# First 512 tokens projected weight by weight, rotary tables without decay, one convolution group a tile

### Which function is being tuned?

```python
mod = silu(c) @ ada_w + ada_b
shift_m, scale_m, gate_m, shift_f, scale_f, gate_f = split(mod, 6)
h = x * (1 + scale_m) + shift_m
z = h @ w_in                     # 3584 columns: cg, xin, bg, q, k, v, g of 512 each
y_conv = bg * conv3(cg * xin)    # causal, three taps
q = rotary(q); k = rotary(k) * 128 ** -0.5
# retention, 4 heads of 128, chunks of 128 tokens, decay exp(log_g * distance):
#   scores = q k^T * decay inside a chunk, plus q times the state carried over chunks
y_ret = silu(g) * groupnorm(retention(q, k, v))   # per head, epsilon 1e-5
x = layernorm(2 ** 0.25 * x + gate_m * (concat(y_conv, y_ret) @ w_out))
h = x * (1 + scale_f) + shift_f
x = layernorm(2 ** 0.25 * x + gate_f * ((silu(h @ w_gate) * (h @ w_up)) @ w_down))
```

### What was edited?

The q, k, v and g projections of the first four tiles move out of the loop: for each of the w_in blocks 3 to 6, TensorE projects all four tiles as soon as that block has landed (banks of PSUM in turn), and the second token block's 8 transposes follow. The loop begins at n = 1; its iterations 1 to 3 have no projections, and each iteration 1 to 11 has one convolution group (two at n = 10). The ada blocks keep a single buffer: block n is asked for by GpSimd near the end of its iteration n, after the state update, and TensorE uses it as the second fill item of iteration n+1. The rotary tables lose the decay (192 columns a tile rather than 1536, four tiles in a load); the decay of k goes into the copy of v, and that of q into the epsilon of the group norm. The gating of the retention output and the scaling of the state move from VectorE to GpSimd. x of the second block is asked for when w_in block 4 has landed, the gate biases after it; the folding of w_out starts one iteration earlier.

```diff
-    x(1, 1, 0, 4)
-    F[1].append(("ada", 0))
-    x(2, 1, 4, 8)
-    F[2].append(("ada", 1))
-    conv(2, 1, 0)
-    conv(3, 1, 1)
...
+    for n in range(1, 12):
+        if n in (2, 3, 4, 5):
+            x(n, 2, (0, 2, 5, 6)[n - 2], (2, 5, 6, 8)[n - 2])
+        if n in (8, 9):
+            x(n, 3, 4 * (n - 8), 4 * (n - 7))
+        first, last = (n + 3, n + 4) if n < 10 else (13, 15) if n == 10 else (15, 16)
+        for i in range(first, last):
+            conv(n, i // 4, i % 4)
+        if n <= 8:
+            F[n].insert(1, ("ada", n - 1))
...
-    gL4 = A.alloc([4], F32)
+    dec = A.alloc([12], F32)
+    gL4, vdec, eps4 = dec[:, 0:4], dec[:, 4:8], dec[:, 8:12]
...
-    adab = [A.alloc([8, 512], BF16, at=at) for at in (G0, Y0 + 24576, Y0 + 8192, Y0 + 16384)]
...
+    qk_t = [A.alloc([1024], BF16, at=Y0 + 16384 + 2048 * i) for i in range(4)] + [qk_tm[n % 2] for n in range(4, NT)]
+    v_t = [A.alloc([512], BF16, at=G0 + 8192 + 1024 * i) for i in range(4)] + [v_tm[n % 2] for n in range(4, NT)]
+    sg_t = [A.alloc([512], F32, at=Y0 + 24576 + 2048 * i) for i in range(4)] + [sg[n % 2] for n in range(4, NT)]
...
+            def proj_first(t, j, bk):
+
+                for kc in range(8):
+                    ins = e.matmul(ps[bk], lhsT=hT[0][:, kc, t * 128:(t + 1) * 128], rhs=win[:, 3 + j, kc, :],
+                                   start=(kc == 0), stop=(kc == 7))
...
+            e.wait_ge(d_win[3], 16)
+            for t in range(4):
+                e.wait_ge(s["dve_u"], t + 1)
+                proj_first(t, 0, 4 + t).then_inc(s["pe_qk"], 1)
+            e.wait_ge(d_win[4], 16)
+            for t in range(4):
+                e.wait_ge(s["dve_yc"], t + 1)
+                proj_first(t, 1, t).then_inc(s["pe_qk"], 1)
+            e.wait_ge(d_win[5], 16)
+            for t in range(4):
+                e.wait_ge(s["dve_rb"], t + 1)
+                proj_first(t, 2, 4 + t).then_inc(s["pe_vg"], 1)
+            e.wait_ge(d_win[6], 16)
+            for t in range(4):
+                e.wait_ge(s["dve_rb"], 4 + t + 1)
+                proj_first(t, 3, t).then_inc(s["pe_vg"], 1)
+            e.wait_ge(s["d_x"], 128)
+            for dc in range(8):
+                if dc < 4:
+                    e.wait_ge(s["act_v"], dc + 1)
+                else:
+                    e.wait_ge(s["act_sg"], dc - 3)
+                x_group(dc, (dc + 4) % 8)
...
-                    e.wait_ge(d_ada[j % 2], 16 * (j // 2 + 2))
+                    e.wait_ge(d_ada[0], 16 * (j + 2))
...
+                if n < 4:
+                    fill(FILL[n][0])
+                elif n < NT:
+                    e.wait_ge(s["act_h"], 8 * (n // 4) + 4)
+                    e.wait_ge(s["dve_rb"], 2 * n)
+                    proj_tok(n, 0, s["pe_qk"])
...
+            def v_evac(n, bk):
+                for h in range(4):
+                    hs = slice(h * 128, (h + 1) * 128)
+                    ins = e.activation(out=v_t[n][:, hs], in_=ps[bk][:, hs], func=AF.Copy, scale=vdec[:, h:h + 1])
+                ins.then_inc(s["act_v"], 1)
+
+            e.wait_ge(s["d_mask"], 48)
+            for t in range(4):
+                e.wait_ge(s["pe_vg"], t + 1)
+                v_evac(t, 4 + t)
+            for t in range(4):
+                e.wait_ge(s["pe_vg"], 4 + t + 1)
+                e.activation(out=sg_t[t], in_=ps[t], func=AF.Silu).then_inc(s["act_sg"], 1)
+            for dc in range(8):
+                h_evac(8 + dc, (dc + 4) % 8)
...
+            def rotate(r, n, bk):
+
+                tab = rope[(n // 4) % 2][:, n % 4, :]
+                src = ps[bk].rearrange("p (h t f) -> p h t f", h=4, t=2)
+                ctab = tab[:, 0:64].unsqueeze(1).unsqueeze(1).to_broadcast([128, 4, 2, 64])
+                stab = tab[:, 64:192].rearrange("p (t f) -> p t f", t=2).unsqueeze(1).to_broadcast([128, 4, 2, 64])
+                e.wait_ge(s["pe_qk"], r + 1)
+                e.wait_ge(d_rope[(n // 4) % 2], 16 * (n // 8 + 1))
+                if r >= 2:
+                    e.wait_ge(s["pl_qk"], r - 1)
+                e.tensor_tensor(out=rA[r % 2], in0=src, in1=ctab, op=ALU.mult)
+                e.tensor_tensor(out=rB[r % 2], in0=src[:, :, ::-1, :], in1=stab, op=ALU.mult).then_inc(s["dve_rb"], 1)
+
+            for t in range(4):
+                rotate(t, t, 4 + t)
+            for t in range(4):
+                rotate(4 + t, t, t)
...
-                if n >= 2:
-                    e.wait_ge(s["act_rn"], 4 * (n - 1))
-                    e.wait_ge(s["pe_try"], n - 2)
-                    e.tensor_tensor(out=yret, in0=rn.rearrange("p a b -> p (a b)"), in1=sg[n % 2],
-                                    op=ALU.mult).then_inc(s["dve_yret"], 1)
+                if 4 <= n < NT:
+                    rotate(2 * n, n, 0)
+                    rotate(2 * n + 1, n, 1)
...
-                    e.wait_ge(s["dve_u32a"], n)
-                    e.tensor_tensor(out=U32, in0=U32, in1=gL4.unsqueeze(2).to_broadcast([128, 4, 128]), op=ALU.mult).then_inc(s["dve_u32"], 1)
...
-            for j in range(2):
-                e.wait_ge(s["pe_ada"], 4)
-                ada_load(j, ADA_LATER[j])
+            e.wait_ge(s["pe_ada"], 4)
+            ada_load(0, ADA_LATER[0])
             e.wait_ge(s["pl_c"], 1)
+
+            def qk_add(r, n, c0):
+                e.wait_ge(s["dve_rb"], r + 1)
+                e.tensor_tensor(out=qk_t[n][:, c0:c0 + 512], in0=rA[r % 2].rearrange("p a b c -> p (a b c)"),
+                                in1=rB[r % 2].rearrange("p a b c -> p (a b c)"), op=ALU.add).then_inc(s["pl_qk"], 1)
+
+            for t in range(4):
+                qk_add(t, t, 0)
+            for t in range(4):
+                qk_add(4 + t, t, 512)
...
-                    e.tensor_scalar(out=ve, in0=mv[:, :, 1], scalar1=LN_EPS, scalar2=None, op0=ALU.add).then_inc(s["pl_ve"], 1)
+                    e.tensor_tensor(out=ve, in0=mv[:, :, 1], in1=eps4, op=ALU.add).then_inc(s["pl_ve"], 1)
                     e.wait_ge(s["pl_ve"], n - 1)
                     e.wait_ge(s["act_rn"], 4 * (n - 2))
                     e.tensor_tensor(out=rstd, in0=ve, in1=mhalf, op=ALU.pow).then_inc(s["pl_rstd"], 1)
-                if n < NT:
-                    for qi in range(2):
-                        e.wait_ge(s["dve_rb"], 2 * n + qi + 1)
-                        e.tensor_tensor(out=qk_tm[n % 2][:, qi * 512:(qi + 1) * 512], in0=rA[qi].rearrange("p a b c -> p (a b c)"),
-                                        in1=rB[qi].rearrange("p a b c -> p (a b c)"), op=ALU.add).then_inc(s["pl_qk"], 1)
-                if 2 <= n < 8:
-                    e.wait_ge(s["pe_ada"], 4 + n - 1)
-                    ada_load(n % 2, ADA_LATER[n])
-                if 5 <= n < 13:
-                    kc = n - 5
+                    e.wait_ge(s["act_rn"], 4 * (n - 1))
+                    e.wait_ge(s["pe_try"], n - 2)
+                    e.tensor_tensor(out=yret, in0=rn.rearrange("p a b -> p (a b)"), in1=sg_t[n - 2],
+                                    op=ALU.mult).then_inc(s["pl_yret"], 1)
+                if 4 <= n < NT:
+                    qk_add(2 * n, n, 0)
+                    qk_add(2 * n + 1, n, 512)
+                if 4 <= n < 12:
+                    kc = n - 4
                     e.wait_ge(s["d_wst"], 16 * (kc + 1))
                     e.wait_ge(s["dve_ada"], 2)
                     e.tensor_tensor(out=wout[:, kc, :], in0=wstage, in1=G_m, op=ALU.mult).then_inc(s["pl_wout"], 1)
+                if n < NT:
+                    e.wait_ge(s["dve_u32a"], n)
+                    e.tensor_tensor(out=U32, in0=U32, in1=gL4.unsqueeze(2).to_broadcast([128, 4, 128]), op=ALU.mult).then_inc(s["pl_u32"], 1)
+                if n < 8:
+                    e.wait_ge(s["pe_ada"], 4 + n)
+                    ada_load(0, ADA_LATER[n])
...
+            e.dma_start(out=rope[0].rearrange("p a b -> p (a b)"), in_=rope_d[0]).then_inc(d_rope[0], 16)
+            e.wait_ge(s["pe_x"], 8)
+            e.wait_ge(d_win[4], 16)
+            x_load(1)
+            e.dma_start(out=rope[1].rearrange("p a b -> p (a b)"), in_=rope_d[1]).then_inc(d_rope[1], 16)
+            e.dma_start(out=G_m, in_=adabg_d[0:1, :].partition_broadcast(128)[:, 0, :]).then_inc(s["d_gates"], 16)
+            e.dma_start(out=G_f, in_=adabg_d[1:2, :].partition_broadcast(128)[:, 0, :]).then_inc(s["d_gates"], 16)
             e.dma_start(out=lnT[:, 0:8], in_=ln1gT_d).then_inc(s["d_lnT"], 16)
             e.dma_start(out=lnT[:, 8:16], in_=ln1bT_d).then_inc(s["d_lnT"], 16)
-            e.dma_start(out=G_m, in_=adabg_d[0:1, :].partition_broadcast(128)[:, 0, :]).then_inc(s["d_gates"], 16)
-            e.dma_start(out=G_f, in_=adabg_d[1:2, :].partition_broadcast(128)[:, 0, :]).then_inc(s["d_gates"], 16)
-            for n in range(NT):
-                if n == 0:
-                    e.wait_ge(s["pe_qk"], 1)
-                    x_load(1)
-                if n + 1 < NT:
-                    e.wait_ge(s["dve_rb"], 2 * n + 2)
```

(122 more changed lines are left out.)

42 lines of the change are left out of this document (3 added, 39 removed).

### Where does the old version spend its time?

The page is one execution under the profiler, slowest core; times in us unless marked ns, Lnnn a source line. Parts: engine busy times, 40 slices in busy tenths (PEclk is TensorE's granted clock), DMA queues, the critical chain, the costliest instruction groups (busy, mean ns, idle before and its releaser), DMA issues.

```text
span 955.8 us, 12598 instructions; the slowest of 8 cores (949.1 to 955.8 us)
## 1 busy us (share of the span) xinstructions
PE 806.3 (84%) x4248; PEld 391.4 (41%) x4248; DVE 442.1 (46%) x793; ACT 218.5 (23%) x342; POOL 309.6 (32%) x286
## 2 busy tenths in 40 slices
PE   2084789889889789669999999999999999987980
PEld 2031344544544344434444444444444444433330
DVE  0034145556566576436556974311224422456365
ACT  1020232432442143541334110011110011122112
POOL 4001122244342353112244620043210065277456
PEclk9578799999999999789999999999999999999886
DMA  9999955486333177115759970085450099587823
GB/s 187 176 159 179 199 127 117 99 212 135 97 111 98 57 156 133 44 45 80 97 80 159 143 104 1 1 155 65 69 65 0 1 134 120 49 125 122 118 61 132
DMA packets 127037, 100.63 MB, mean 105 GB/s; under 512 B 94464, under 2 KB 114176, under 8 KB 126976
## 3 DMA queue, kind: packets, MB, share of 16 engines
q0 software_dynamic: 111280, 43.00, 41.5%
q1 hardware_dynamic: 15696, 56.84, 18.3%
HBM read 134.43 MB, written 8.39 MB: 149 GB/s over the span
## 4 chain that ended last, share of the span: by engine, by line
PE 68%; DVE 8%; DMA 8%; issue 5%; POOL 5%; ACT 3%; another core or an unknown queue 2%; POOLq 0%; DVEq 0%; ACTq 0%; SPq 0%
PE ps L509 30%; PE ps L534 13%; PE ps L344 10%; PE ps L336 7%; DMA arena<-w_in 5%; PE ps L393 4%; DMA arena<-w_up 2%; POOL arena L952 2%; DVE arena L719 2%; PE ps L400 1%; POOL arena L899 1%; DVE arena L696 1%; DVE arena L689 1%; DVE arena L734 1%
## 5 line engine op out<-in xcount | busy, mean ns | idle before, releaser
L509 PE MATMUL ps<-arena 128*128 128x512 bf16 x1408 | 313.1, 384 | 15.2 <-DMA arena<-w_up 15.2
L509 PEld LDWEIGHTS ps<-arena 128*128 128x128 bf16 x1408 | 138.8, 99 | 186.0 <-issue 25.0
L534 PE MATMUL ps<-arena 128*128 128x512 bf16 x704 | 154.2, 379 | 0.6 <-DVE arena L846 0.6
L826 DVE TENSOR_TENSOR arena<-ps,arena 128x512 bf16<-128x512 f32 x88 | 60.6, 690 | 197.3 <-PE ps L509 166.1
L344 PE MATMUL ps<-arena 128*128 128x512 bf16 x512 | 118.6, 386 | 18.0 <-DMA arena<-w_in 18.0
L634 ACT ACTIVATE arena<-ps 128x512 f32<-128x512 f32 x88 | 52.1, 594 | 294.2 <-PE ps L509 293.3
L534 PEld LDWEIGHTS ps<-arena 128*128 128x128 bf16 x704 | 68.8, 98 | 83.9 <-issue 1.0
L336 PE MATMUL ps<-arena 128*128 128x512 bf16 x384 | 90.1, 392 | 9.3 <-DVE arena L707 5.2
L948 POOL TENSOR_TENSOR arena<-arena 128x1024 bf16<-128x1024 f32 x22 | 52.2, 2371 | 120.0 <-PE ps L534 119.9
L344 PEld LDWEIGHTS ps<-arena 128*128 128x128 bf16 x512 | 49.4, 99 | 73.9 <-issue 22.9
L899 POOL TENSOR_SCALAR arena<-arena 128x1 f32<-128x1 f32 x32 | 19.9, 622 | 171.9 <-DVE arena L722 171.9
(11 more groups left out here) (79 smaller groups left out, 760.4 us busy)
## 6 DMA issues: line engine op xcount, KB each, us to landing
arena<-x SPq DMA_DIRECT2D x32, 512.0 KB, 8.6
arena<-ada_w POOLq DMA_DIRECT2D x12, 1024.0 KB, 18.6
arena<-rope SPq DMA_DIRECT2D x16, 768.0 KB, 5.8
arena<-w_gate POOLq DMA_DIRECT2D x44, 256.0 KB, 6.4
arena<-w_up POOLq DMA_DIRECT2D x44, 256.0 KB, 7.2
arena<-w_down SPq DMA_DIRECT2D x22, 512.0 KB, 5.3
out<-arena SPq DMA_DIRECT2D x16, 512.0 KB, 2.8
arena<-w_in POOLq DMA_DIRECT2D x7, 1024.0 KB, 66.5
```

What stands on the lines that cost most here:

```text
L509: ins = e.matmul(ps[pb + gu], lhsT=wgu[w][:, gu, kc, :], rhs=h2T[b][:, kc, :], start=(kc == 0), stop=(kc == 7))
L534: ins = e.matmul(ps[pb + half], lhsT=aT[:, tb, fi, t * 128:(t + 1) * 128], rhs=wd_s[:, fi, half * 512:(half + 1) * 512], start=(fi == 0), ...
L826: e.tensor_tensor(out=aT[:, b, fi, :], in0=ps[2 * (k % 2) + 1], in1=sgate[k % 4], op=ALU.mult).then_inc(s["dve_a"], 1)
```

### What were the times without the change?

| what | value |
|---|---|
| time, median of 3 runs | 955.86 us (955.59 to 959.42) |
| the profiled execution's own time | 957.49 us |
| its span on the slowest core | 955.8 us |
| TensorE busy | 806.3 us (84%) |
| VectorE, ScalarE, GpSimd busy | 442.1, 218.5, 309.6 us |
| TensorE busy in 80 to 100 us | 4.92 of 20 us |
| TensorE busy in 120 to 400 us | 243.4 of 280 us |
| TensorE busy in 500 to 700 us | 198.8 of 200 us |
| TensorE's wait for the folding of w_out on GpSimd (L932), once, at n = 12 | 4.0 us |
| one of GpSimd's q and k adds (L923) | 1466 ns |

### What was expected?

Bound by w_in's landing up to 107 us, then by TensorE with small waits. Terms: -15 - 4 + 36 - 10 + 3 = "about +9", less a little for VectorE: +7 us, so 963 us, range 946 to 976.

### Faster or slower?

The kernel now needs 1.3% more time.

| | the kernel before | the changed kernel |
|---|---|---|
| time, median | 957.64 us (955.59 to 959.74) | 971.07 us (969.45 to 997.9) |
| ratio to before, 95% interval | | 1.0126 (1.0101 to 1.0151) |
| span, slowest core (median of eight) | 955.8 us (952.0 us) | 970.3 us (962.2 us) |
| feed-forward part begins, slowest core | 423.93 us | 438.17 us |

The changed kernel is slower by 1.3%, some 12 us. All of it arises ahead of the feed-forward part, which begins 14.24 us later on the slowest core, while the span is 14.5 us longer (medians of the eight cores: some 10 us each). The medians are over all executions, but every ratio leaves out those in which one die ran slower than the other, here the one of 997.9 us.

The account below looks back on a forecast made before the run.

Parts of the forecast that it names:

- 3 us of rounding and relief of VectorE: End of the sum: "about +9", less a little for VectorE, becomes +7 us; VectorE's lost 1.4 us a tile counted as nothing.
- w_in's landing bounds the start: Up to 107 us: TensorE stands still 15.1 us before the last two w_in blocks and 2.9 us before that.
- The early projections gain 14 to 16 us: At 107 us: four tiles projected rather than one; three tiles are worth 20.7 us, 14 to 16 us net.
- The fold of w_out one iteration earlier gains 4 us: At n = 12: the fold holds TensorE for 4 us; coming an iteration earlier, it gains another 4 us.
- The late ada blocks cost 36 us of waits, 29 net: Iterations 2 to 8: 2 x 10 + 5 x 3.3 = 36 us new waits, some 10 swallowing present ones, 3 for restarts.
- the 3 us for restarts at the lower clock: Behind long ada waits: TensorE restarts at the lower clock (5.14 us for 3.45), costing 3 us more.
- The scaling on GpSimd counts only as 1.5 us ahead of each ask: Between state update and ada ask: GpSimd's scaling takes about 1.5 us, within at least 12 us to the ada product.
- The rival: From the follow-up runs: work moved to GpSimd is what costs; with scaling back on VectorE, 958 us or less; no chance given.

Follow-up runs that it names:

- the kernel with both costs removed: Against the changed kernel: two ada buffers, and at n = 13 the six w_gate and w_up loads ahead of the state's scaling; 952.38 us, ratio 0.9928.

### Why was the prediction wrong in size: two terms too large, one left out?

The forecast was slower by 7 us: a loss of 29 us from late ada blocks, against a gain of 19 us (15 from projecting the first four tiles while w_in lands, 4 from folding w_out one iteration earlier), and 3 us of rounding and relief of VectorE; as written, its terms add up to +10 and not to "about +9". The kernel was slower by 12 us (ratio 1.0126). The direction and its reason held; what failed is the size of both large terms, and a term that the sum does not have. The loss from the ada blocks is 13.8 us, the gain that remains without the losses is 6.9 us, and 5.8 us more are lost to the order of GpSimd's stream in iteration 13.

**The main cause of the loss is that the ada blocks have one buffer and are asked for at the end of an iteration, just ahead of their use.** With two buffers for them and nothing else altered the kernel took 958.99 us, at a ratio of 0.9982 to the kernel before where the changed kernel has 1.0126: 13.8 us less. With one buffer but the ask ahead of the state's scaling it took 960.8 us (1.0003), 11.8 us less.

- *w_in's landing bounds the start.* Right. Before, TensorE stood 15.1 us ahead of the last two blocks; after, 7.74 us ahead of the last one, with the three other blocks' projections done.

- *The early projections gain 14 to 16 us.* Right as a mechanism, too large. With two ada buffers, so that no block is late, iteration 4 begins 71.0 - 58.4 = 12.6 us earlier than before, counted from the start of the last w_in product (medians of the eight cores). A little was lost at once to the clock: the last block's 32 matmuls took 9.30 us behind their wait, where 32 at the full rate take 7.07; the kernel before lost 1.5 of these 2.2 us at the same place (5.14 us for 3.62 in the timeline; the prediction set 5.14 against the chain's 3.45). More is given back later: iterations 4 to 11 take 207.7 - 58.4 = 149.3 us, where they took 212.5 - 71.0 = 141.5. Two causes suggest themselves. One is work put off: one convolution group more (3 products of 1.73 us) is left at iteration 4 than before, and five x groups (the transposes of one eighth of a token block) fewer. The other is in the waits: with one convolution group in every tile, TensorE now waits for the state update, which stands behind the convolution on VectorE, in 11 tiles for 14.0 us, before in 6 tiles for 7.4; against that the 5.2 us of waits between neighbouring groups nearly vanish. How these divide the 7.8 us was not tried, so this part of the account is argued and not shown.

- *The fold of w_out one iteration earlier gains 4 us.* Right. TensorE's wait of 4.0 us for the fold is gone, and iteration 12 takes 15.4 us for 21.4; most of the other 2.0 us is the clock, as the 24 matmuls behind that wait took 7.03 us and now take 5.34.

- *The late ada blocks cost 36 us of waits, 29 net.* The right mechanism, twice too large; this term was mis-sized the most. Measured were 8.78 and 7.13 us for the two long waits, forecast at 10 each, and 0.8 to 1.8 us for the five short ones, forecast at 3.3 each: 22.5 us on the slowest core, 18.8 us on the median core, and 13.8 us by removal. The step that failed is the time from the state update to the block: the loads that were waited for took 8.5 to 10.8 us on the slowest core, where 10.7 was taken as the least, and the scaling on GpSimd took 1.04 us and not 1.5, together about 2 us less in most iterations. Then waits for ScalarE's copies of x lay in the shadow of the ada waits, and came out (1.6 to 6.4 us) when those went. Of the 3 us for restarts at the lower clock a part did not go with the waits: the first of these ada products took 3.57 us for 1.89 behind its wait, and 3.18 us with two buffers and no wait.

- *The scaling on GpSimd counts only as 1.5 us ahead of each ask.* Here the sum left a term out, for what else stands behind it in GpSimd's stream. Because GpSimd now scales the state, its stream stands until the state update; in iteration 13 six load issues (5.4 us) follow, and only then the inverse deviation that the layer norm waits for. TensorE lost 5.37 us and ran the next projections at the lower clock (5.77 us for 3.62). With the six issues moved ahead of the scaling the kernel took 964.56 us (ratio 1.0066), 5.8 us less.

The errors cancelled in part: 29 - 19 - 3 = +7 forecast; 13.8 + 5.8 - 6.9 = +12.7 measured, the last from the kernel with both costs removed (952.38 us, ratio 0.9928). The rival, that work moved to GpSimd costs as such, fell for the scaling: with it back on VectorE the median core's span was 962.8 us against 962.2. For the gating of the retention output, which moved too, it was not tried.

On the load's length the Trainium skill, page "DMA: Bandwidth & Descriptors", section "Anatomy of one DMA — SWDGE (gpsimd) path", has a fit of 2.0 us plus the bytes over 436 GB/s; for the 1 MB that lands this makes an estimate of 4.4 us, and for the 2 MB of float32 that are read for it 6.8 us. No load of an ada block here was that quick: 8.5 us was the least on the changed kernel's slowest core and 7.9 us on any core of any run behind it, and the measurement decides. The Trainium skill's page "Trainium Kernel Development and Optimization", section "Best Practices", says to double-buffer so that loads overlap with compute. The runs agree (13.8 us) and add that most of it came with one buffer and an earlier ask (11.8 us).

### What carries over to other kernels?

Emptying iterations of their work also takes away the time that hid the loads used there: before moving work forward, set the time from the ask of every load to its use against what TensorE still has between the two. When an operation moves onto an engine that also issues loads and makes small values for others, look at everything behind it in that engine's stream: the operation took 1.04 us, but what it waited for held up six issues and the inverse deviation behind them. And an ask belongs as soon as its buffer is free, not behind an unrelated wait.

### What was not expected of the hardware?

- An earlier ask did not win what it was earlier by. Asked for at 121.77 us and not at 126.97, the block of the first long wait took 12.9 us to land and not 10.8, and the wait was 5.27 us and not 8.78: 5.2 us earlier, 3.5 us won (each on the slowest core of its run). Why the loads take longer there is not shown.
- The granted clock was 0.50 in a stretch in which TensorE worked 1.98 of 10 us, and behind a wait of 5.37 us the next 16 matmuls took 5.77 us for 3.62.
